# Fewer modulation groups up front, two norms from one pass, and the third tile's weights split first

## The diff under test

- Four groups (0 to 3) are computed up front. The side task starts at group 4 and runs 15 turns in each of three SwiGLU sublayers, the last of them (layer 1, first SwiGLU) through its down projection too; group 33 is computed twice. The coefficient of the residual (`coef`), which needs later groups, is formed at the start of the down projection.
- The final norm is no stage of its own. The last down projection of the first block also gathers the squares of gain times x, the root of the first sum enters the second, and the modulated norm of the second block is computed from x directly. GpSimd writes the normed x back afterwards, beside the first projection of the second block.
- In a head, the split of the third tile's weights (tile index 2) is issued on ScalarE and VectorE ahead of the evacuation of the first tile, and ScalarE takes the norm's root ahead of the second tile's split.

```diff
@@ constants @@
-ADA_UP_FRONT = (*range(3 * D // S), ADA_GROUPS - 1)
+ADA_UP_FRONT = 2 * D // S
+ADA_TURNS = (2 * FC + 2 * DC) // RING
...
@@ gemm, ScalarE @@
-                    if head and isinstance(i, int) and t == 0:
-                        pass
+                    if head and isinstance(i, int) and t < 2:
+                        if t == 0:
+                            split_hi(K, act, kb, 2 % RING, 2 % SPLIT, g0 + 2)
                     elif not (last and j == turn - 1):
                         split_hi(K, act, kb, (j + 1) % RING, (j + 1) % SPLIT, g0 + t + 1)
                     elif nxt is not None:
...
@@ gemm, VectorE @@
+                dve_first(dve)
+
             def body(i, last):
                 for j in range(turn):
                     t = turn * i + j
-                    if head and isinstance(i, int) and t == 0:
-                        pass
+                    if head and isinstance(i, int) and t < 2:
+                        if t == 0:
+                            split_lo(K, dve, kb, 2 % RING, 2 % SPLIT, g0 + 2)
                     elif not (last and j == turn - 1):
                         split_lo(K, dve, kb, (j + 1) % RING, (j + 1) % SPLIT, g0 + t + 1)
                     elif nxt is not None:
...
@@ Modulation @@
-                c = K.c_act[:, self.c0 + n:self.c0 + n + 1]
+                if self.last:
+                    c = K.c_turn[:, bass.ds(DC * (i + self.turn) + n, 1)]
+                else:
+                    c = K.c_act[:, n:n + 1]
...
@@ first_block, VectorE @@
+            own = ADA_FIRST - (ADA_GROUPS - ADA_TURNS)
+            turns = K.c_turn[:].rearrange("p (t k) -> p t k", k=DC)
+            v.tensor_copy(turns[:, 0:own, :], K.c_act[:, None, 0:DC].to_broadcast([P, own, DC]))
+            v.tensor_copy(turns[:, own:, :], K.c_act[:, None, DC:2 * DC].to_broadcast([P, ADA_TURNS - own, DC]))
             link = Chain(dve, step)
-            for n, g in enumerate(ADA_UP_FRONT):
+            for n, g in enumerate(range(ADA_UP_FRONT)):
...
@@ Squares @@
     def by_act(self, act, src, o, slot):
-        act.wait_ge(self.K.sq_added.sem, self.K.sq_added(o))
-        self.K.nc.scalar.activation(self.sq[:, slot:slot + 1, :], src, ACT.Square).then_inc(self.K.sq_done.sem, 1)
+        A = self.K.nc.scalar.activation
+        act.wait_ge(self.K.sq_added.sem, self.K.sq_added(self.n * o))
+        A(self.sq[0][:, slot:slot + 1, :], src, ACT.Square).then_inc(self.K.sq_done.sem, 1)
+        if self.gain is not None:
+            A(self.sq[1][:, slot:slot + 1, :], src, ACT.Square, scale=self.K.cols[:, bass.ds(self.gain + o, 1)]).then_inc(self.K.sq_done.sem, 1)
...
+        for n in range(self.n):
+            pool.wait_ge(K.sq_done.sem, K.sq_done(self.n * o + n + 1))
+            pool.wait_ge(K.sq_added.sem, K.sq_added(self.n * o + n + 1))
+            K.nc.gpsimd.tensor_tensor(self.acc[n][:], self.acc[n][:], self.sq[n][:, slot, :], ALU.add).then_inc(K.sq_added.sem, 1)
...
@@ Rms.rms_pe @@
-        for t in range(NT):
-            mm(total[:, t:t + 1], self.acc[:, t * P:(t + 1) * P], K.ones[:, 0:1], start=t == 0, stop=False, skip_group_check=True)
+        for n, (acc, _) in enumerate(self.parts):
+            for t in range(NT):
+                a = n * NT + t
+                mm(total[:, a:a + 1], acc[:, t * P:(t + 1) * P], K.ones[:, 0:1], start=a == 0, stop=False, skip_group_check=True)
         pe.wait_ge(K.sq_done.sem, K.sq_done(0))
-        for t in range(NT):
-            last = mm(total[:, t:t + 1], self.last[:, t * P:(t + 1) * P], K.ones[:, 0:1], start=False, stop=True, skip_group_check=True)
+        for n, (_, end) in enumerate(self.parts):
+            for t in range(NT):
+                a = n * NT + t
+                last = mm(total[:, a:a + 1], end[:, t * P:(t + 1) * P], K.ones[:, 0:1], start=False, stop=True, skip_group_check=True)
         last.then_inc(K.rms_sum.sem, 1)
         pe.wait_ge(K.rms_step.sem, K.rms_step(1))
         for t in range(NT):
...
@@ Modulated @@
         K = self.K
+        self.rms_act(act)
         second_weights()
-        self.rms_act(act)
...
-        v.tensor_scalar(K.coef[:], self.gate, 1.0, self.half, ALU.add, ALU.mult).then_inc(K.x_written.sem, 1)
...
+class FinalModulated(Modulated):
+
+
+    OWN = 6
+
+    def __init__(self, K, gain, scale, shift, final, row):
+        super().__init__(K, gain, scale, shift)
+        self.final, self.row = final, row
+        self.own_root, self.own_r, self.own_row, self.own_copied, self.own_scaled = (K.sem(f"final_{n}") for n in ("root", "r", "row", "row_copied", "scaled"))
+        self.r, self.both = K.final_small
+
+    def pe(self, pe):
+        K, mm = self.K, self.K.nc.tensor.matmul
+        self.rms_pe(pe)
+        for t in range(NT):
+            last = mm(K.ps[self.OWN][:, t * P:(t + 1) * P], self.r[:, t:t + 1].to_broadcast([P, P]), K.ident, start=True, stop=True)
+        last.then_inc(self.own_row, 1)
+
+    def rms_act(self, act):
+        K, A = self.K, self.K.nc.scalar.activation
+        act.wait_ge(K.rms_sum.sem, K.rms_sum(1))
+        A(self.r[:], K.ps[self.SUM][:, 0:NT], ACT.Sqrt, bias=col(K, "eps"), scale=1.0 / D).then_inc(self.own_root, 1)
+        act.wait_ge(self.own_r, 3)
+        A(K.rs[:], self.both[:], ACT.Sqrt, bias=col(K, "eps"), scale=1.0 / D).then_inc(K.rms_root.sem, 1)
+
+    def rms_dve(self, dve):
+        K, v = self.K, self.K.nc.vector
+        dve.wait_ge(K.x_written.sem, K.x_written(1))
+        v.tensor_tensor(K.gain[:], K.gain[:], self.final, ALU.mult).then_inc(K.x_written.sem, 1)
+        dve.wait_ge(self.own_root, 1)
+        v.reciprocal(self.r[:], self.r[:]).then_inc(self.own_r, 1)
+        dve.wait_ge(self.own_r, 1)
+        v.tensor_tensor(self.both[:], self.r[:], K.ps[self.SUM][:, NT:2 * NT], ALU.mult).then_inc(self.own_r, 1)
+        dve.wait_ge(self.own_r, 2)
+        v.tensor_tensor(self.both[:], self.both[:], self.r[:], ALU.mult).then_inc(self.own_r, 1)
+        dve.wait_ge(K.rms_root.sem, K.rms_root(1))
+        v.reciprocal(K.rs[:], K.rs[:]).then_inc(self.own_r, 1)
+        dve.wait_ge(self.own_r, 4)
+        v.tensor_tensor(K.rs[:], K.rs[:], self.r[:], ALU.mult).then_inc(K.rms_step.sem, 1)
+        dve.wait_ge(K.x_written.sem, K.x_written(2))
+
+    def act(self, act, second_weights):
+        super().act(act, second_weights)
+        act.wait_ge(self.own_row, 1)
+        self.K.nc.scalar.activation(self.row[:], self.K.ps[self.OWN][:], ACT.Copy).then_inc(self.own_copied, 1)
+
...
+    def pool(self, pool):
+        K = self.K
+        pool.wait_ge(self.own_copied, 1)
+        pool.wait_ge(K.scaled.sem, K.scaled(DC))
+        for c in range(DC):
+            K.nc.gpsimd.tensor_tensor(K.x[:, c, :], K.x[:, c, :], self.row[:], ALU.mult).then_inc(self.own_scaled, 1)
+            pool.wait_ge(self.own_scaled, c + 1)
+            K.nc.gpsimd.tensor_scalar(K.x[:, c, :], K.x[:, c, :], self.final[:, c:c + 1], None, ALU.mult)
...
@@ project @@
+    def coefficients(dve):
+        dve.wait_ge(free.sem, free(0))
+        nc.vector.tensor_scalar(K.coef[:], gate, 1.0, half, ALU.add, ALU.mult).then_inc(K.coef_done.sem, 1)
+        dve.wait_ge(K.coef_done.sem, K.coef_done(1))
...
@@ second_block @@
-    head = Modulated(K, col(K, "mix_pre", 0, 8), sc1, sh1, gt1, 1.0)
+    row = K.at("final_row", [P, S], F32, A + 100 * 1024)
+    head = FinalModulated(K, col(K, "mix_pre", 0, 8), sc1, sh1, col(K, "final_g", 0, 8), row)
...
@@ build @@
-                norm(K, "nf", K.x, col(K, "final_g", 0, 8), squares=Squares(K, "nf", K.h_at + 4 * S * 4))
...
-                ada = {"f00": (len(ADA_UP_FRONT) - 1, 0, turns), "f01": (len(ADA_UP_FRONT) - 1 + turns, 0, turns),
-                       "f10": (ADA_FIRST, DC, ADA_GROUPS - 1 - ADA_FIRST)}.get(step)
-                swiglu(K, step, d[f"gu{layer}{s}"], d[f"dn{layer}{s}"], nxt, head, ada)
+                ada = {"f00": ADA_UP_FRONT, "f01": ADA_UP_FRONT + turns, "f10": ADA_GROUPS - turns}.get(step)
+                swiglu(K, step, d[f"gu{layer}{s}"], d[f"dn{layer}{s}"], nxt, head, gate, ada, double=step == "f11")
```

More of the change, by code:

```diff
@@ L200, in setup @@
     K.rs, K.pad4 = sb("rms_rs", [P, NT]), sb("rms_pad", [P, NT])
+    K.final_small = [sb(n, [P, NT]) for n in ("final_r", "final_both")]
     K.t = at("h_scaled", [P, DC, S], F32, K.h_lo_at)
     K.arena = (K.top[0] + 31) // 32 * 32
+    K.coef_done = K.count("coef_done")
     K.silu_done, K.gu_hi_done, K.gu_lo_done = K.count("silu_done"), K.count("gu_hi_done"), K.count("gu_lo_done")
@@ L253, in rolled, with gemm @@
     body(n - 1, True)
-def gemm(K, w, kb, n_tiles, nxt, mm, pe_wait, act_evac=None, dve_evac=None, turn=4, post=None, side=None, head=None, squares=None, fetched=RING, fetch=RING, aside=None, slots_free=None):
+def gemm(K, w, kb, n_tiles, nxt, mm, pe_wait, act_evac=None, dve_evac=None, turn=4, post=None, side=None, head=None, squares=None, fetched=RING, fetch=RING, aside=None, slots_free=None, dve_first=None):
     nc = K.nc
@@ L411, with __init__ @@
     STEP = ((0, 1), (2,), (3,), ())
```

(84 more changed lines are left out.)

38 lines of the change are left out of this document (19 added, 19 removed).

## What the kernel has to compute

```python
def rms_norm(x, g):
    xf = x.astype(jnp.float32)
    y = xf * lax.rsqrt(jnp.mean(xf * xf, axis=-1, keepdims=True) + EPS)
    return (y * g.astype(jnp.float32)).astype(x.dtype)

def first_block(...):
    c_act = jax.nn.silu(c)
    for layer in range(DEPTH):
        mod = (c_act @ ada_w[layer] + ada_b[layer]).reshape(bsz, N_SUB, 3, D_MODEL)[:, :, :, None, :]

        def modulate(t, sub):
            return rms_norm(t, norm_g[layer, sub]) * (1.0 + mod[:, sub, 1]) + mod[:, sub, 0]

        h = modulate(x, 0)
        x = x + HALF_STEP * (1.0 + mod[:, 0, 2]) * swiglu(h, ...)
...
    return rms_norm(x, final_norm_g)

def second_block(x, c, ...):
        mod = jax.nn.silu(c) @ ada_w[l] + ada_b[l]
        sh1, sc1, gt1, sh2, sc2, gt2 = [m[:, None, :] for m in jnp.split(mod, 6, axis=-1)]
        h = rms_norm_2(x, norm_mix_pre[l]) * (1.0 + sc1) + sh1
        proj = h @ w_in[l]
...
```

## Baseline

| what | before |
|---|---|
| time, median of 3 runs (lowest, highest) | 3922.09 us (3921.05, 3924.54) |
| the profiled execution: its time, its span | 3924.56 us, 3922.8 us |
| busy: TensorE, VectorE, ScalarE, GpSimd | 3529.8, 1987.0, 1184.5, 287.7 us |
| mean granted TensorE clock of the execution | 0.939 of full speed |
| DMA in the first 67.5 us | 0.73 of the engines busy, 288 GB/s (410 GB/s in its steady stretch) |
| granted clock from 2521 to 2544 us (final norm and the norm after it) | 0.57 |
| TensorE idle before its full-tile matmuls (line 369, h_hi by w_hi) until VectorE's low split | 18.9 us |
| reductions of the side modulation on TensorE | 328 records in 41 turns (eight a turn) |

### One profiled run, no edit

The page is one execution under the profiler, slowest core; times in us unless marked ns, Lnnn a source line. Parts: engine busy times, 40 slices in busy tenths (PEclk is TensorE's granted clock), DMA queues, the critical chain, the costliest instruction groups (busy, mean ns, idle before and its releaser), DMA issues. The chain is left out here.

```text
span 3922.8 us, 57796 instructions
## 1 busy us (share of the span) xinstructions
PE 3529.8 (90%) x22498; PEld 2877.6 (73%) x22498; DVE 1987.0 (51%) x2836; ACT 1184.5 (30%) x1615; POOL 287.7 (7%) x227
## 2 busy tenths in 40 slices
PE   4999999379999999999999999895498898998998
PEld 3888777257888788876678888784376787876887
DVE  7555562764554555355443433345645675255343
ACT  2222223432222222232242322221123453323231
POOL 1000000120000000010100000100001332011000
PEclk9999999579999999999999999896698998998999
DMA  6555322003555455321022222220021000221222
GB/s 246 182 187 181 106 87 87 2 27 118 190 179 180 146 182 184 114 81 65 1 92 97 90 97 103 69 86 7 0 96 41 7 8 17 103 84 70 97 97 75
DMA packets 103078, 380.41 MB, mean 97 GB/s; under 512 B 11264, under 2 KB 14976, under 8 KB 102528
## 3 DMA queue, kind: packets, MB, share of 16 engines
q1 hardware_dynamic: 102912, 378.04, 27.7%
HBM read 375.90 MB, written 2.10 MB: 96 GB/s over the span
## 5 line engine op out<-in xcount | busy, mean ns | idle before, releaser
L369 PE MATMUL bank<-h_hi,w_hi 128*128 128x512 f32 x2624 | 1031.3, 393 | 32.3 <-DVE w_lo L236 18.9
L371 PE MATMUL bank<-h_hi,w_lo 128*128 128x512 f32 x2624 | 1025.1, 391 | 0.0
L370 PE MATMUL bank<-h_lo,w_hi 128*128 128x512 f32 x2624 | 1024.8, 391 | 0.0
L236 DVE TENSOR_TENSOR w_lo<-w_raw,w_hi 128x1024 fp32r<-128x1024 f32 (+2 forms) x480 | 630.5, 1314 | 582.3 <-ACT w_hi L230 574.8
L230 ACT ACTIVATE w_hi<-w_raw 128x1024 fp32r<-128x1024 f32 (+2 forms) x480 | 526.5, 1097 | 338.6 <-PE bank L371 284.3
L369 PEld LDWEIGHTS bank<-h_hi,w_hi 128*128 128x128 f32 x2624 | 495.0, 189 | 145.8 <-issue 22.5
L371 PEld LDWEIGHTS bank<-h_hi,w_lo 128*128 128x128 f32 x2624 | 494.6, 188 | 105.0
L370 PEld LDWEIGHTS bank<-h_lo,w_hi 128*128 128x128 f32 x2624 | 495.1, 189 | 101.2
L369 PE MATMUL bank<-f_gu_hi,w_hi 128*128 128x512 f32 x704 | 274.9, 390 | 0.0
L371 PE MATMUL bank<-f_gu_hi,w_lo 128*128 128x512 f32 x704 | 274.0, 389 | 0.0
L370 PE MATMUL bank<-f_gu_lo,w_hi 128*128 128x512 f32 x704 | 273.9, 389 | 0.0
(11 more groups left out here) (590 smaller groups left out, 4533.0 us busy)
## 6 DMA issues: line engine op xcount, KB each, us to landing
w_raw<-in_gu SPq DMA_DIRECT2D x176, 512.0 KB, 4.4
ada_tiles<-in_ada SPq DMA_DIRECT2D x164, 512.0 KB, 4.3
w_raw<-in_dn SPq DMA_DIRECT2D x64, 704.0 KB, 4.0
w_raw<-in_w_ff SPq DMA_DIRECT2D x64, 512.0 KB, 3.5
w_raw<-in_w_hyb SPq DMA_DIRECT2D x36, 512.0 KB, 3.5
ada_up<-in_ada SPq DMA_DIRECT2D x7, 2048.0 KB, 26.5
w_raw<-in_w_rkv SPq DMA_DIRECT2D x24, 512.0 KB, 3.5
w_raw<-in_w_attn SPq DMA_DIRECT2D x20, 512.0 KB, 3.5
```

Source lines behind the costliest of these rows:

```text
L236: K.nc.vector.tensor_tensor(K.w_lo[:, half, 0:kb * P], K.w_raw[:, slot, 0:kb * P], K.w_hi[:, half, 0:kb * P].bitcast(F32), ALU.subtract).t ...
L369: nc.tensor.matmul(K.ps[bank][:], wh, hi, start=start, stop=False)
L370: nc.tensor.matmul(K.ps[bank][:], wh, lo, start=False, stop=False)
L371: last_mm = nc.tensor.matmul(K.ps[bank][:], wl, hi, start=False, stop=stop)
```

## A guess before measuring

The prediction took the kernel as bound by TensorE (90% busy), with the change acting mostly where TensorE waits. Its terms, 19.5 + 14 + 4 - 4 - 1 = 32.5 us saved, gave about 3889 us, range 3880 to 3898.

## On the chip

Change in run time: -0.39%.

The changed kernel takes 3907.17 us (median of 7 runs, 3903.63 to 3912.94) against 3922.52 us (median of 7, 3921.05 to 3924.67): ratio 0.9961, 95% interval 0.995 to 0.9973. It is faster by about 15 us, 0.4%; the forecast was 33 us, and the time lies above its range. The profiled execution took 3909.56 us, with a span of 3907.7 us.

What follows compares the result with a forecast made beforehand.

Steps and rivals of the forecast that it cites:

- the sum: Whole kernel: 19.5 + 14 + 4 - 4 - 1 = 32.5 us saved, hence about 3889 us.
- start: Start, before the first norm's matmuls: four groups up front, 6.3 MB less, stage ends near 48 us, 19.5 us saved.
- double norm: Last square to first scaled chunk: second pass over x leaves the path, about 8 us instead of 21.9, 14 saved.
- weight splits: Eight heads: third tile's split ahead of the evacuation gives 0.5 to 1 us each, 4 us saved of 18.9 waited.
- modulation: Gate/up and down stages: 45 turns instead of 41, TensorE pays for the reductions, 4 us lost.
- GpSimd: Beside the first attention tiles: GpSimd's sixteen operations on x may slow VectorE, 1 us lost.

## Looking back

### Why the prediction was wrong

The forecast was 3889 us, 33 us less than before; measured were 3907 us, 15 us less. The step that failed is the sum itself: it has terms for the places that the change rewrote (start, double norm, weight splits, modulation, GpSimd) and puts the matmuls of all other stages at no change, without a reason. Some 3888 of them became slower, 25 us by the rows.

The main cause is a side effect of the memory layout. A new 480-byte table and two small tiles, put ahead of the work area (the memory behind the fixed buffers, where a stage keeps its operands), moved its start from byte 115840 to 116384 of the partition, 32 bytes off the place within 512 bytes that the weights have. Large matmuls that stream both of their operands from there slowed from 226.7 to 233.3 ns, those of the hybrid mixer's projection, which stream one of two, to 231.0. Moved back to the weights' place, with the change otherwise whole, the kernel took 3887.74 us, some 20 us less than the 3907.17 and 3908.62 us measured with the start where the change left it. The kernel before, with its work area moved by 32 bytes and nothing else, took 3945.58 us instead of 3923. The whole times differ by 3 to 5 us less than the rows give; that rest is not explained.

The stages, from the first chunk that a norm scales to that of the next norm, by the profiled executions:

| stage, us | before | after | after, work area at the weights' place |
|---|---|---|---|
| start to first scaled chunk | 73.8 | 54.6 | 54.5 |
| first SwiGLU | 384.1 | 388.7 | 384.9 |
| hybrid mixer | 491.6 | 490.2 | 488.0 |
| second SwiGLU | 382.6 | 387.9 | 385.5 |
| third SwiGLU | 380.5 | 388.6 | 386.0 |
| mLSTM | 444.1 | 448.2 | 445.3 |
| fourth SwiGLU, to its last residual update | 364.4 | 367.7 | 363.8 |
| double norm | 22.7 | 7.9 | 8.2 |
| second block's mixer | 1005.3 | 996.8 | 1000.7 |
| last feed-forward and end | 373.7 | 377.1 | 370.7 |

Between the last two columns lie 24.1 us outside the mixer of the second block; the rows give 23.4 for the matmuls outside it. The mixer itself varies: the changed kernel, profiled a second time, spent 1005.8 us there instead of 996.8 with the same instructions. So its few microseconds in a single profile cannot be put down to a change. In these two profiles they hide 3.9 of the 24.1 us.

Point by point:

- The start: that four modulation groups up front instead of seven, 6.3 MB less, would save 19.5 us was right; it was 19.2. The forecast that ScalarE's squares wait for the first weight tile, and that the fourth group would be slowed by GpSimd, was right too: the tile came at 34.01 instead of 49.42 us, and the group's seven operations took 9.97 us instead of 5.47.
- The double norm between the two blocks: 8 us in place of 21.9 were forecast, 14 saved; it was 7.1 us, 14.8 saved.
- Splitting the third tile's weights ahead of the first tile's evacuation was put at 4 us. TensorE's waits for split weights in the eight heads (the first tiles behind a norm) fell from 14.3 to 12.7 us, 1.6 us. The mechanism was half seen. The wait before the third tile fell to 0.66 us in every head (from 1.08 in SwiGLU, 2.96 and 3.02 in the hybrid mixer and the mLSTM, 1.53 and 2.47 in the second block), but a new wait stands before the fourth tile: 1.65, 1.70 and 1.62 us in the three SwiGLU heads with modulation beside them, 1.00 us in the hybrid mixer and the mLSTM, 0.45 in the second block's mixer. The split takes ScalarE first; the table load and the evacuation start later, and everything behind them slips until the fourth tile's weights are late. VectorE in the first head shows it (timelines). Before, where the norm's first chunk was scaled at 73.84 us:

```profile
84.94 2.40 DVE L448 SCALAR_TENSOR_TENSOR ada_acc<-ada_tiles,c_act,ada_acc 128x512 f32<-128x512 f32 x3
88.69 1.23 DVE L236 TENSOR_TENSOR w_lo<-w_raw,w_hi 128x1024 fp32r<-128x1024 f32 x1 [1.35 <-ACT w_hi L230]
89.83 0.68 DVE L773 TENSOR_TENSOR f_prod_t<-f_sil_t,bank 128x512 f32<-128x512 f32 x1
```

  After, where it was scaled at 54.63 us:

```profile
69.47 1.23 DVE L240 TENSOR_TENSOR w_lo<-w_raw,w_hi 128x1024 fp32r<-128x1024 f32 x1 [4.18 <-ACT w_hi L234]
70.61 0.48 DVE L460 TENSOR_SCALAR ada_acc<-ada_tiles,c_act 128x512 f32<-128x512 f32 x1
71.13 2.40 DVE L463 SCALAR_TENSOR_TENSOR ada_acc<-ada_tiles,c_act,ada_acc 128x512 f32<-128x512 f32 x3
73.45 0.68 DVE L864 TENSOR_TENSOR f_prod_t<-f_sil_t,bank 128x512 f32<-128x512 f32 x1
74.82 0.69 DVE L866 TENSOR_TENSOR f_gu_lo<-f_prod_t,f_gu_hi 128x512 fp32r<-128x512 f32 x1 [0.70 <-ACT f_gu_hi L857]
75.43 1.53 DVE L463 SCALAR_TENSOR_TENSOR ada_acc<-ada_tiles,c_act,ada_acc 128x512 f32<-128x512 f32 x2
76.89 1.22 DVE L240 TENSOR_TENSOR w_lo<-w_raw,w_hi 128x1024 fp32r<-128x1024 f32 x1
```

  The modulation, which VectorE used to work off while it waited for the split's high part, now comes behind the split. The product (f_prod_t), which ScalarE's copy and its next split wait for, stands behind 2.9 us of it and starts 18.8 us after the first chunk instead of 16.0. TensorE had finished the third tile and waited 1.65 us, until 78.16. By time, with the work area at a multiple of 64 bytes, the changed kernel took 3900.23 us with the split put back where it was and 3895.01 with it ahead, with overlapping intervals: that it helps at all is not shown by the times.
- The four added turns of modulation were put at 4 us. TensorE's reductions in the third SwiGLU's down projection take 3.8 us; before the change there were none. With the work area at the weights' place the stage grew by 5.5 us, 1.2 us of it from the waits of the point above.
- GpSimd's sixteen operations on x beside the attention projection were put at 1 us. They do slow VectorE (its weight splits there take 1290 instead of 1219 ns in the mean). What TensorE pays differs between executions. In the first profile GpSimd's first operation was held up (5.08 us) and VectorE's eight low splits of h took 5.38 us as before; TensorE gained only the 0.45 us above. In a second profile of the same kernel GpSimd's operation took 1.77 us, the eight splits 8.30 us, and TensorE waited 1.18 and 0.59 us for them. Four other runs with the same work on GpSimd, which differed in buffer places and in one case in the third tile's split, went the second way too. So the term is mostly about 1.8 us rather than 1. TensorE in the second profile:

```profile
2544.22 0.50 PE L364 MATMUL bank<-h_lo,w_hi 128*128 128x512 f32 x1 [1.18 <-DVE h_lo L695]
2545.31 2.33 PE L364 MATMUL bank<-h_lo,w_hi 128*128 128x512 f32 x9 [0.59 <-DVE h_lo L695]
```

- The sum: at the weights' place the changed kernel takes 3887.74 us, 35.5 us less than the kernel before on the same chip, where 32.5 were summed. Its terms for the start, the norm and the turns held, the split was over-sized by 2.4 us and GpSimd's work under-sized. That the total still comes so close is in part luck: by the profiles the hybrid mixer and the mixer of the second block were 3.6 and 4.6 us shorter and the last feed-forward 3.0, and the second SwiGLU, which has no added turn, 2.9 longer. Of these the sum had only the heads' waits (1.3 us of the first, 1.8 of the third); the second block's mixer varies by more than its 4.6 us.

### What to carry to other kernels

When a change adds or resizes a small buffer, compare the mean duration of the costliest group of instructions before and after, for each operand, before explaining anything else: 6 ns in 389 over thousands of matmuls took back more than the 14.8 us that the double norm gave. In fp32 matmuls like these, place both streamed operands and the weights at the same offset within 256 bytes, and round later buffers to that place rather than to a power of two. And where an evacuation is put behind a weight split, look one tile further for the wait that it pushes there.

### What was not expected of the hardware

- The pace of 128x128 by 512-column fp32 matmuls at full granted clock depends on where their operands lie to each other. With both streamed operands moved together against the weights it was 226.7 ns a matmul at a distance of 0 or 256 bytes (modulo 512), 228.9 at 64 and 229.0 at 320, 233.3 at 32 and 288, 232.1 to 233.3 at 128 and 233.3 at 384. With the low operand alone moved it was 231.0 at 32, 231.9 at 64 and 233.3 at 128. Moving all buffers together by 32 bytes changes nothing (3922.68 us). The records of the weight loads keep their median (187 to 188 ns). Other distances, other types, the weights moved alone and the question whether two reads meet in the memory were not tried; that they meet is an explanation by argument only.
- The Trainium skill, "SBUF — State Buffer", sections "SBUF: two separate sides" and "Who interferes with whom", says that TensorE never waits on anyone there and that its two read ports, for the moving operand and for the weight load, are independent. In these runs TensorE's pace is not independent of where the operands lie: a move of 32 bytes between them cost 22 us in 3923, and here the measurement decides. Which access waits, if one does, no run shows.
- By the same sections of the Trainium skill, GpSimd and VectorE share a port pair as an exclusive lock when VectorE has two SBUF inputs and the GpSimd instruction reads SBUF. The trace agrees: seven accumulations take 5.47 us alone and 9.97 to 10.77 us beside GpSimd's additions.
- Which of the two is held up is not fixed by the program: with the same instructions, VectorE's eight low splits of h beside GpSimd's first operations on x took 5.38 us in one execution and 8.30 in another.
- The mixer of the second block took between 996.8 and 1005.8 us in two executions of one kernel; the execution times of the changed kernel spread over 9 us, those of the kernel before, timed beside it, over 4.
